# Phase-table products of a state-space branch, computed per group of 64 states on two column tiles

### What does this kernel compute?

```python
ug = uf.reshape(Bsz, S, SSM_GROUPS, SSM_GROUP)          # 32 groups of 16 channels
...
xr = jnp.einsum('bsgc,gpc->bsgp', ug, bbr)              # bbr, bbi: (group, 64 states, 16 channels)
xi = jnp.einsum('bsgc,gpc->bsgp', ug, bbi)
a_r = jnp.broadcast_to(ar, xr.shape)
a_i = jnp.broadcast_to(ai, xr.shape)
_, _, hr, hi = lax.associative_scan(_complex_linear_combine, (a_r, a_i, xr, xi), axis=1)
```

### Which lines change?

Each tile's product is made as two matmuls for each part, one for each 64 states with that group's 16 channels only; they write partitions 0 to 63 and 64 to 127 of the same bank. VectorE then multiplies and sums 16 channels in place of 32, with a compact input matrix BBC. The padded matrix BP is still needed elsewhere and is now copied from BBC. The key mask VK8 lay where BBC now lies; it moves into the place of the raw input and is loaded when that is no longer read.

```diff
@@ pe_prior
             for c in range(2):
-                mm = pe.matmul(bank(4 + t % 2)[:, c * 32 * NPB:(c + 1) * 32 * NPB],
-                               TJ[:, (2 * t + c) * P:(2 * t + c + 1) * P], utok[:, :, 32 * t:32 * t + 32],
-                               start=True, stop=True)
+                for g in range(2):
+                    j0 = (2 * t + c) * P + 64 * g
+                    c0 = 32 * t + 16 * g
+                    mm = pe.matmul(bank(4 + t % 2)[64 * g:64 * g + 64, c * 16 * NPB:(c + 1) * 16 * NPB],
+                                   TJ[:, j0:j0 + 64], utok[:, :, c0:c0 + 16], start=True, stop=True)
             mm.then_inc(g_done, 1)
@@ dve_prior
-            g = bank(4 + t % 2)[:, 0:64 * NPB].rearrange("p (n c) -> p n c", c=32)
-            b = lambda c: BP[:, c * 512 + 32 * t:c * 512 + 32 * t + 32].unsqueeze(1).to_broadcast(
-                [P, 2 * NPB, 32])
-            gt = lambda c: GT[:, c * 448:(c + 1) * 448].rearrange("p (n c) -> p n c", c=32)
+            g = bank(4 + t % 2)[:, 0:32 * NPB].rearrange("p (n c) -> p n c", c=16)
+            b = lambda c: BBC[:, c * 256 + 16 * t:c * 256 + 16 * t + 16].unsqueeze(1).to_broadcast(
+                [P, 2 * NPB, 16])
+            gt = lambda c: GT[:, c * 32 * NPB:(c + 1) * 32 * NPB].rearrange("p (n c) -> p n c", c=16)
@@ GpSimd: small loads
-                     (DC[:, 6:7], halo_on), (VK8[0:8, :], valid_k),
+                     (DC[:, 6:7], halo_on),
...
+            pool.wait_ge(blk_done, U1)
+            pool.dma_start(VK8[0:8, :], valid_k).then_inc(vk_loaded, 16)
             pool.wait_ge(cum_ready, 1)
@@ VectorE: input matrix
+                link(TT(BBC[:, c * 256:(c + 1) * 256], BBAR[:, c * 256:(c + 1) * 256], BTMP[:, 0:256], op))
                 for g in range(2):
                     r = slice(64 * g, 64 * g + 64)
-                    TT(BP[r, c * 512:(c + 1) * 512].rearrange("p (t c) -> p t c", t=16)[
-                        :, :, 16 * g:16 * g + 16],
-                       t3(BBAR[r, c * 256:(c + 1) * 256]), t3(BTMP[r, 0:256]), op)
+                    dve.tensor_copy(BP[r, c * 512:(c + 1) * 512].rearrange("p (t c) -> p t c", t=16)[
+                        :, :, 16 * g:16 * g + 16], t3(BBC[r, c * 256:(c + 1) * 256]))
@@ VectorE: forget_sums
+                dve.wait_ge(vk_loaded, 16)
                 TT(FFE[0:8, :], FFE[0:8, :], VK8[0:8, :], ALU.add).then_inc(cum_ready, 1)
```

More of the change, by code:

```diff
@@ L203 @@
 B_COL = {"fk": 0, "ck": 4, "fv": 8, "cv": 12, "su": 16, "fq": 20, "cq": 24, "gate": 28}
-N_SMALL = 12
+N_SMALL = 11
 EXP_STEP, SIN_STEP = 3, 14
@@ L280, in hybrid_layer @@
         BP = at("BP", 199.25, 2 * 512)
-        GT = at("GT", 203.25, 2 * 448)
-        VK8 = at("VK8", 203.25, S)
+        GT, BBC = at("GT", 203.25, 2 * 16 * 2 * NPB), at("BBC", 205, 512)
+        VK8 = at("VK8", 120.5, S)
         VROW, SUB = at("VROW", 203.25, PRIOR), at("SUB", 191.25, HALF)
@@ L373, in hybrid_layer @@
             sem("scan_" + n) for n in ("bu", "turned", "yadd", "scanned", "back", "state", "ch", "y_done"))
-        xres_loaded = sem("own_x_loaded")
+        xres_loaded, vk_loaded = sem("own_x_loaded"), sem("valid_keys_loaded")
         qbd_ready = sem("q_halo_ready")
```

### What did one profiled run look like?

How to read it: one execution, slowest core, us unless ns; L and a number is a source line. 1 busy time by engine, 2 the same in 40 slices (tenths; PEclk the granted TensorE clock), 3 DMA queues, 4 the chain that set the end, 5 groups by cost and what they waited for, 6 DMA issues and landing times.

```text
span 673.9 us, 11079 instructions; the slowest of 8 cores (670.8 to 673.9 us)
## 1 busy us (share of the span) xinstructions
PE 633.1 (94%) x4627; PEld 579.9 (86%) x4627; DVE 295.2 (44%) x810; ACT 160.7 (24%) x341; POOL 95.8 (14%) x171
## 2 busy tenths in 40 slices
PE   4999999999999999999998999999999689999993
PEld 3899888899999799978897898899978689999882
DVE  4797962778755644034433452000220334334112
ACT  4627223212122200235443340002122020000101
POOL 2300000000243644302222220000001000000001
PEclk9999999999999989999998999999999979999997
DMA  7512111010122103699976648994556938998000
GB/s 236 185 55 73 64 63 62 1 63 1 63 86 73 44 25 127 176 321 307 347 263 227 207 147 241 328 340 157 193 179 174 325 124 264 300 300 264 1 1 31
DMA packets 19606, 108.51 MB, mean 161 GB/s; under 512 B 3346, under 2 KB 4914, under 8 KB 8420
## 3 DMA queue, kind: packets, MB, share of 16 engines
q1 hardware_dynamic: 15408, 97.01, 43.0%
q0 software_dynamic: 3568, 10.73, 5.7%
q10 hardware_dynamic: 580, 0.06, 0.1%
HBM read 107.23 MB, written 0.56 MB: 160 GB/s over the span
## 4 chain that ended last, share of the span: by engine, by line
PE 89%; DVE 6%; ACT 1%; DMA 1%; issue 1%; POOL 1%; POOLq 0%; SPq 0%; DVEq 0%
PE PS L456 30%; PE PS L516 15%; PE PS L524 11%; PE PS L1459 8%; PE PS L1023 6%; PE PS L483 3%; PE PS L714 2%; PE PS L700 2%; PE PS L555 2%; PE PS L585 1%; PE PS L596 1%; PE PS L475 1%; DVE SB L826 1%; PE PS L762 1%; PE PS L499 1%; PE PS L932 1%
## 5 line engine op out<-in xcount | busy, mean ns | idle before, releaser
L456 PE MATMUL PS<-XF,RAW 128*128 128x130 f32 x832 | 96.2, 279 | 6.0 <-DVE XF L916 6.0
L456 PEld LDWEIGHTS PS<-XF,RAW 128*128 128x128 f32 x832 | 95.9, 195 | 6.2 <-issue 6.1
L516 PE MATMUL PS<-WH,XH 128*128 128x256 f32 x288 | 85.2, 296 | 0.0
L516 PE MATMUL PS<-WL,XH 128*128 128x256 f32 x288 | 81.5, 283 | 0.0
L516 PE MATMUL PS<-WH,XL 128*128 128x256 f32 x288 | 81.4, 283 | 0.0
L456 PE MATMUL PS<-XRES,RAW 128*128 128x130 f32 x512 | 61.3, 279 | 0.0
L456 PEld LDWEIGHTS PS<-XRES,RAW 128*128 128x128 f32 x512 | 59.7, 194 | 1.2 <-issue 1.0
L516 PEld LDWEIGHTS PS<-WH,XH 128*128 128x128 f32 x288 | 54.9, 191 | 2.8 <-ACT VC L537 0.6
L516 PEld LDWEIGHTS PS<-WL,XH 128*128 128x128 f32 x288 | 55.1, 191 | 0.0
L516 PEld LDWEIGHTS PS<-WH,XL 128*128 128x128 f32 x288 | 54.9, 191 | 0.0
L524 PE MATMUL PS<-XH,WH 128*128 128x512 f32 (+1 forms) x128 | 47.0, 367 | 0.0
(11 more groups left out here) (343 smaller groups left out, 1046.4 us busy)
## 6 DMA issues: line engine op xcount, KB each, us to landing
RAW<-in_w_slots SPq DMA_DIRECT2D x87, 1024.0 KB, 6.4
XRAW<-in_xT SPq DMA_DIRECT2D x8, 513.0 KB, 8.1
MB<-cum_scratch POOLq DMA_DIRECT2D x8, 512.0 KB, 16.4
MB<-in_rel POOLq DMA_DIRECT2D x8, 320.0 KB, 5.4
RAW<-in_w_slots SPq DMA_DIRECT2D x8, 128.0 KB, 10.5
MRAW<-in_memT POOLq DMA_DIRECT2D x1, 1024.0 KB, 15.6
XRES<-in_x_own POOLq DMA_DIRECT2D x1, 520.0 KB, 4.7
GROW<-in_g_row POOLq DMA_DIRECT2D x1, 512.0 KB, 7.9
```

What stands on the lines that cost most here:

```text
L456: mm = pe.matmul(dst[:, f, :], w[:, c0:c0 + P], x[:, k, :], start=(k == 0), stop=(k == nk - 1))
L516: mm = pe.matmul(dst[:, 0:256], x_[:, k, p0:p0 + P], w_(q)[:, w], start=(k == 0 and x_ is xh and w_ is wh), stop=(k == KD - 1 and x_ is xl ...
```

### What were the times without the change?

| | before |
|---|---|
| time, median of 3 runs | 675.29 us (675.27 to 676.17) |
| the profiled execution's own time | 675.83 us |
| its span on the slowest core | 673.9 us (cores 670.8 to 673.9) |
| TensorE matmul busy | 633.1 us, 94% |
| TensorE weight load busy | 579.9 us, 86% |
| VectorE busy | 295.2 us, 44% |
| ScalarE and GpSimd busy | 160.7 us (24%) and 95.8 us (14%) |
| granted TensorE clock, mean of the cores | 0.984 to 0.989 |
| chain that ended last | TensorE 89%, VectorE 6% |

### What happened to the run time?

Run time went down by 0.65%.

The changed kernel takes 671.09 us, median of 6 runs, against 675.28 us for the kernel before, median of 6: a ratio of 0.9935, 95% interval 0.9921 to 0.9948, 4.2 us less.

What follows compares the result with a forecast made beforehand. TensorE was taken to set the end from 112 to 160 us and to stay the chain behind the stage. Terms -6.0 + 3.2 - 1.2 = -4.0 us gave 671.4 us, range 669.2 to 674.4.

Steps and rivals of the forecast that it cites:

- Matmuls: Phase-table products on TensorE: 128 matmuls of 112 columns at 54 ns, 6.9 us in all, so 6 us less.
- Switch of tile shape: TensorE changing tile shape around the products: some 0.29 us in each of eleven visits gives 3.2 us back.
- Stops for VectorE: Two stops of TensorE's stream while VectorE catches up: gone once VectorE's four operations halve in width, 1.2 us less.
- What was put off the path: Compact matrix costs VectorE under 1 us early; key mask's later load has 13 us of room; neither on the chain.
- The strongest way to the other side: In eight-matmul visits tiles hardly overlap; switches cost 3.2 us, only the stops are won: 677.3 us; chance of slower 0.07.

### Why was the prediction right?

The prediction was 671.4 us; measured were 671.09. Its mechanism holds. The stage from the first of these products to the first matmul of the scan took 57.9 us in place of 62.0, since TensorE works two column tiles of 64 states at once and VectorE, with half the width, no longer stops it. With all products on one of the two tiles, and nothing else changed, the kernel took 676.8 us, 0.9 us more than the kernel before on the same chip, and a matmul of 112 columns cost 96 ns in place of 49. With the old full-width matmuls put back and VectorE narrow the stage took 60.3 us.

**Matmuls, forecast -6.0 us.** The forecast set 128 matmuls (as the trace counts them) at 54 ns, 6.9 us, against 12.9 us before. Its price came from another place of the same kernel that writes two 64-column tiles in turn, scaled by columns. A visit is what TensorE does for one or two state tiles between two projection blocks: between one of 8 matmuls (0.53 us) and one of 16 (0.92 us) lie 49 ns for each, 6.2 us for 128. That is 6.6 us less than the 12.85 us before. The borrowed price was too high, most likely because it holds part of what it costs to go in, which the next term counts again: in the chain each of the four visits there takes 1.93 us for 32 matmuls. If 0.15 us of that is for going in, as here, 56 ns are left for 130 columns, by an estimate 48 ns for 112.

**Switch of tile shape, forecast +3.2 us.** The forecast took 0.29 us a visit from another column-tiled matmul of the kernel (by the rows that it names, 0.10 going in and 3.02 against 2.85 us behind, it is 0.27, and 3.0 us in all). Measured is 3.8 us: 0.15 us going in (7.85 - 6.2 us over 11 visits) and 0.20 us in the projection block behind (50.10 against 47.90 us over 11). That it belongs to the visit was shown by making 8 visits of the 11, with the same matmuls: the stage went from 57.9 to 57.3 us, though a new stop of 0.23 us came in. With all products on one tile both parts stayed, at 0.14 and about 0.2 us, so the second tile is not what costs. This term was 0.6 us too small, mostly in the way in, which the other matmul showed at 0.10 us.

**Stops for VectorE, forecast -1.2 us.** The two stops of 0.55 and 0.67 us are gone, as forecast. So are the 0.23 us by which each visit behind a stop was longer (0.99 us against 0.76); the forecast had them among its 12.9 us of matmuls, but they are VectorE's doing, 1.7 us in all. The measured terms in the forecast's order make -6.6 + 3.8 - 1.2 = -4.0 us. The matmuls gave 0.6 us more than forecast and the switch took 0.6 us more: that these two misses cancel is luck. Alone, VectorE's half width with the old matmuls brought the stage from 62.0 to 60.3 us, and the kernel to 0.9961 of the time before. Column tiles with VectorE at its old width brought it to 60.1 us and 0.9974, with stops of 0.96 and 0.86 us. So VectorE's part is worth still more once TensorE is fast: taken away last, it is 2.1 us (60.08 - 57.94), since a faster TensorE stops longer for the same VectorE.

**What was put off the path.** The compact matrix and its copies cost VectorE 0.4 us more than the padded matrix did (2.1 us against 1.7), where the forecast had under 1 us. The key mask landed at 55.7 us and was read at 62.9. The first product starts within 0.2 us of where it did; from core to core that start differs by up to 2 us, so a cost of some tenths would not be seen. Behind the stage TensorE stayed the chain, and the 4.0 us arrive at the end: 4.2 us measured.

**The strongest way to the other side** was that in visits of eight matmuls the tiles hardly overlap, at 677.3 us, 2.0 us more than before. The condition did not hold, but the price was right for the stage: with all products on one tile, and so no overlap, the stage took 64.0 us, 2.0 us more than before. The kernel took only 0.9 us more (interval 0.2 to 1.5 us). The granted clock goes with the difference: behind the stage, from 180 to 270 us, it was 0.98 on five of the eight cores of the kernel before, the slowest among them, and on only one here, not the slowest (1.00 on the others); in the kernel before a core with 0.98 there needed about 2 us longer. That is one execution of each, so how much of the 1.1 us it explains stays open.

The page "TensorEngine Tiling (Array Packing)" of the Trainium skill, section "Key Properties", says that different tiles can load weights and multiply in parallel, and that a change of tiling mode drains TensorE. The runs agree with the first for the matmuls, by 96 ns on one tile against 49 on two, and fit the second, by 0.15 and 0.20 us at each visit; that it is a drain and nothing else was not separated.

### What carries over to other kernels?

A product on 128 columns of which half the results are not used can be cut into two column tiles with half the streamed columns each. The stream time halves (12.4 us without stops, 6.2 us on two tiles) only because the two tiles run at once, so the outputs must lie on different halves of the partitions. Count the visits before counting the columns: here each change of shape cost 0.35 us, as much as seven of the new matmuls at 49 ns, and over half of the 6.1 us won in streaming went back that way. Measure a two-engine change by halves: here the halves alone gave 1.7 and 1.9 us, both together 4.0, because the slower engine of the two takes back what the other wins.

### What did the runs show of the hardware that was not expected?

The order in the program hardly matters to the overlap. With the matmuls of the first column tile turned to stand ahead of those of the second (four and four in the trace, which shows a float32 matmul as two), a visit of 8 took 0.54 us against 0.53, one of 16 took 0.97 against 0.92. Stretches of 0.05 us in one visit of 8 of that kernel (stretch, its length, TensorE busy and, in brackets, the number of these matmuls that touch the stretch, granted clock, and two columns on DMA) show the count still rising by two about every 0.1 us; in the stretch with three the first of a pair has started, and the second follows 0.02 us later:

```profile
133.17:133.22 0.05, 0.05 (x2) 1.00 1.22 328
133.22:133.27 0.05, 0.05 (x3) 1.00 0.69 164
133.27:133.32 0.05, 0.05 (x4) 1.00 1.27 492
133.32:133.37 0.05, 0.05 (x6) 1.00 0.00 0
```

On one tile alone matmuls start singly, about 0.1 us apart, so the two of a pair are on different tiles: the matmuls still waiting for the first column tile did not hold up those behind them for the second. The trace does not name a matmul's tile, so this rests on the starts. How many may wait so was not tried.
